# An encoder layer on eight cores: the down projection as seven products of half-size blocks

## The edit

The hidden activations of a quarter are seen as 2x2 blocks (two halves of the hidden features, two halves of the tokens) and the down weights as 2x2 blocks (two halves of the hidden features, two halves of the output features). Seven products of sums of blocks, 32 matmuls each, replace the eight products, 256 matmuls in all, of a quarter. VectorE makes the five sums of hidden blocks in bf16 (`left_sum`), and adds or subtracts the seven results into the rows from PSUM; one result is copied out by ScalarE and spread over rows by GpSimd. The sums of weight blocks are made once, in the first sequence's merge: 16 pieces are loaded in f32, GpSimd makes five sums of each, ScalarE converts the two plain blocks, and a store writes seven bf16 pieces to HBM; the eight casting DMAs of the down weights go. The weights then come as 28 loads of 512 KB a quarter through ten buffers, in place of 8 of 1 MB through five. Three of the four second norms of a quarter move into the next quarter's `up`, or for the first sequence's last quarter into the value tiles of the second sequence. The `up` tiles start at PSUM bank 2 in place of 0; `mix`, `turn_h` and `x_tile` use banks 6 and 7. The table `wfc` is saved in HBM and loaded again for the second sequence, since a sum uses its place.

```diff
+    DOWN = ((0, 0, False, "A"), (2, 1, False, "B"), (4, 2, False, "D"), (0, 6, True, "E"), (2, 5, True, "F"),
+            (4, 3, True, "G"), (0, 4, False, "H"))
...
-        def down(s, tq, half, sub, fc, bk):
-            return pe.matmul(bk[:, :], hidT[:, fc, sub * 128:(sub + 1) * 128],
-                             wdn[s][(8 * tq + 4 * half + fc // 8) % 5][:, fc % 8, :], start=fc == 0, stop=fc == 31)
+        def down(s, tq, p):
+            b0, _, goes_on, reader = DOWN[p]
+            left = (hidT[:, 0:16, 0:256], hidT[:, 16:32, 256:512], sumr if tq == 3 else sumh, hidT[:, 0:16, 0:256],
+                    sumw, hidT[:, 16:32, 0:256], hidT[:, 0:16, 256:512])[p]
+            until = a_e if reader == "A" else d_res
+            bks = [take(("down", s, tq, p, i), (until, (s, tq, reader, i)), b0 + i) for i in range(2)]
+            if p >= 2:
+                pe.wait_ge(d_sum.sem, d_sum.at((s, tq, p)))
+            def run(i, h):
+                n = 28 * tq + 4 * p + h
+                for c in range(4 * h, 4 * h + 4):
+                    if p < 2 and i == 0:
+                        pe.wait_ge(a_sq.sem, a_sq.at((s, tq, 16 * p + c)))
+                    ins = pe.matmul(bks[i][:, :], left[:, c, i * 128:(i + 1) * 128], wdn[s][n % NWDN][:, c % 4, :],
+                                    start=c == 0 and not goes_on, stop=c == 15, skip_group_check=True)
+                if h == 3:
+                    ins.then_inc(down_mm.sem, down_mm.tick((s, tq, p, i)))
+                elif i == 1:
+                    ins.then_inc(down_mm.sem, down_mm.tick((s, n, "chunk")))
+            for k in range(8):
+                i, h = (k // 4, k % 4) if p == 6 else (k % 2, k // 2)
+                n = 28 * tq + 4 * p + h
+                if i == 0:
+                    pe.wait_ge(wdn_in[n % NWDN].sem, wdn_in[n % NWDN].at((s, n)))
+                run(i, h)
+                if k in (3, 7):
+                    yield
...
             for tq in range(4):
                 up(s, tq)
+                t0 = 4 * tq + 4
                 if tq < 3:
...
+                    mix(s, t0, 6)
+                for p in range(7):
+                    for h, _ in enumerate(down(s, tq, p)):
+                        if tq == 3 and s + 1 < NSEQ:
+                            if p < 6:
+                                x_tile(s + 1, 2 * p + h, 6 + h)
+                            else:
+                                x_tile(s + 1, 12 + 2 * h, 6)
+                                x_tile(s + 1, 13 + 2 * h, 7)
+                        elif tq < 3 and h == 0 and p == 3:
+                            mix(s, t0 + 3, 6)
+                        elif tq < 3 and h == 1 and p < 2:
+                            mix(s, t0 + 1 + p, 6)
+                        elif tq < 3 and h == 1 and p < 6:
+                            turn_h(s, t0 + p - 2, 6)
...
+        def raw_blocks(c):
+            act.wait_ge(blk_in[c % 2].sem, blk_in[c % 2].at(c))
+            if c >= 2:
+                act.wait_ge(comb_out[c % 2].sem, comb_out[c % 2].at(c - 2))
+            copy(comb[c % 2][:, 5:7, :], blk[c % 2][:, 0:4:3, :], a_raw, c)
...
+                    if c in (3, 7, 11):
+                        o_out(s - 1, 13 + c // 4)
...
-        def residual(s, tq, half, sub):
-            key = (s, tq, half, sub)
-            z = row[s][(4 * tq + sub) % NROW][:, half * 512:(half + 1) * 512]
-            dve.wait_ge(down_mm.sem, down_mm.at(key))
-            dve.wait_ge(p_ah.sem, p_ah.at((s, 4 * tq + sub)))
-            dve.tensor_tensor(out=z, in0=bank[place[("down",) + key]][:, :], in1=z,
-                              op=ALU.add).then_inc(d_res.sem, d_res.tick(key))
+        def left_sum(s, tq, p):
+            q = {(h, t): hidT[:, 16 * h:16 * h + 16, 256 * t:256 * t + 256] for h in range(2) for t in range(2)}
+            out, a, b, op = {2: (sumr if tq == 3 else sumh, q[0, 0], q[1, 1], ALU.add),
+                             4: (sumw, q[0, 1], q[1, 1], ALU.add),
+                             6: (q[0, 1], q[0, 1], q[0, 0], ALU.subtract),
+                             3: (q[0, 0], q[0, 0], q[1, 0], ALU.add),
+                             5: (q[1, 0], q[1, 0], q[1, 1], ALU.subtract)}[p]
...
+            dve.tensor_tensor(out=out, in0=a, in1=b, op=op).then_inc(d_sum.sem, d_sum.tick((s, tq, p)))
+        def quarter(s, tq, t, n, i):
+            return row[s][(4 * tq + 2 * t + i) % NROW][:, n * 512:(n + 1) * 512]
+        def second_out(s, tq, i):
+            dve.wait_ge(down_mm.sem, down_mm.at((s, tq, 1, i)))
+            dve.wait_ge(a_e.sem, a_e.at((s, tq, "A", i)))
+            dve.tensor_tensor(out=e12[:, i, :], in0=bank[place["down", s, tq, 1, i]][:, :], in1=e12[:, i, :],
+                              op=ALU.add).then_inc(d_res.sem, d_res.tick((s, tq, "B", i)))
+        def third_out(s, tq, i):
+            z = quarter(s, tq, 1, 1, i)
+            dve.wait_ge(down_mm.sem, down_mm.at((s, tq, 2, i)))
+            dve.wait_ge(p_e.sem, p_e.at((s, tq, i, 1)))
+            dve.tensor_tensor(out=z, in0=bank[place["down", s, tq, 2, i]][:, :], in1=z,
+                              op=ALU.add).then_inc(d_res.sem, d_res.tick((s, tq, "D", i)))
+        def off_diagonal_out(s, tq, p, i):
+            t = p - 3
+            zo, zd = quarter(s, tq, t, 1 - t, i), quarter(s, tq, t, t, i)
+            bk = bank[place["down", s, tq, p, i]]
+            dve.wait_ge(down_mm.sem, down_mm.at((s, tq, p, i)))
+            dve.wait_ge(d_res.sem, d_res.at((s, tq, "D", i)))
+            dve.tensor_tensor(out=zo, in0=bk[:, :], in1=zo, op=ALU.add).then_inc(
+                d_res.sem, d_res.tick((s, tq, "EF"[t] + "o", i)))
+            dve.tensor_tensor(out=zd, in0=zd, in1=bk[:, :], op=ALU.subtract).then_inc(
+                d_res.sem, d_res.tick((s, tq, "EF"[t], i)))
...
+                t0 = 4 * tq + 4
+                nxt = s + 1 if tq == 3 and s + 1 < NSEQ else None
+                left_sum(s, tq, 2)
                 if tq < 3:
...
+                    mix(s, t0)
+                left_sum(s, tq, 4)
+                left_sum(s, tq, 6)
+                if tq < 3:
+                    mix(s, t0 + 1)
+                elif nxt is not None:
+                    x_out(nxt, 1)
+                left_sum(s, tq, 3)
+                left_sum(s, tq, 5)
+                for i in range(2):
+                    second_out(s, tq, i)
+                if tq < 3:
+                    mix(s, t0 + 2)
+                    h_out(s, t0)
+                elif nxt is not None:
+                    x_out(nxt, 3)
+                    x_out(nxt, 5)
+                for i in range(2):
+                    third_out(s, tq, i)
+                if tq < 3:
+                    mix(s, t0 + 3)
+                elif nxt is not None:
+                    x_out(nxt, 7)
+                for p in (3, 4):
+                    for i in range(2):
+                        off_diagonal_out(s, tq, p, i)
+                    if tq < 3:
+                        h_out(s, t0 + p - 2)
+                    elif nxt is not None:
+                        x_out(nxt, 2 * p + 3)
+                for i in range(2):
+                    diagonal_out(s, tq, 5, i)
+                if tq < 3:
+                    h_out(s, t0 + 3)
+                o_out(s, 4 * tq)
+                if nxt is not None:
+                    x_out(nxt, 13)
+                    x_out(nxt, 15)
+                elif tq == 3:
+                    o_out(s, 4 * tq + 1)
+                for i in range(2):
+                    diagonal_out(s, tq, 6, i)
+                    if tq == 3 and nxt is None:
+                        o_out(s, 4 * tq + 2 + i)
...
-        casts += [(wdn_s[i], wdn_d[i].rearrange("p c n -> p (c n)"), wdn_cast[i]) for i in range(8)]
...
+        def combine_blocks(c):
+            b11, b12, b21, b22 = (blk[c % 2][:, q, :] for q in range(4))
+            pool.wait_ge(blk_in[c % 2].sem, blk_in[c % 2].at(c))
+            if c >= 2:
+                pool.wait_ge(comb_out[c % 2].sem, comb_out[c % 2].at(c - 2))
+            for n, (a, b, op) in enumerate(((b12, b22, ALU.subtract), (b21, b11, ALU.subtract), (b11, b22, ALU.add),
+                                            (b21, b22, ALU.add), (b11, b12, ALU.add))):
+                pool.tensor_tensor(out=comb[c % 2][:, n, :], in0=a, in1=b, op=op).then_inc(
+                    p_comb.sem, p_comb.tick((c, n)))
...
+        def spread(s, tq, i):
+            pool.wait_ge(d_res.sem, d_res.at((s, tq, "B", i)))
+            for t in range(2):
+                z = row[s][(4 * tq + 2 * t + i) % NROW][:, t * 512:(t + 1) * 512]
+                pool.wait_ge(p_ah.sem, p_ah.at((s, 4 * tq + 2 * t + i)))
+                pool.tensor_tensor(out=z, in0=z, in1=e12[:, i, :], op=ALU.add).then_inc(
+                    p_e.sem, p_e.tick((s, tq, i, t)))
...
+                if s == 0:
+                    for c in range(3 * dc, min(3 * dc + 3, 16)):
+                        combine_blocks(c)
...
         def load_wdn(s, n):
-            if s == 0 and n < 8:
```

(119 more changed lines are left out.)

72 lines of the change are left out of this document (46 added, 26 removed).

## What the kernel has to compute

```python
D_MODEL = 1024; BATCH = 16; SEQ = 2048; D_FF = 4 * D_MODEL
...
def _sq_relu_mlp(x, w_up, b_up, w_down, b_down):
    h = jnp.square(jax.nn.relu(jnp.einsum('bsd,df->bsf', x, w_up) + b_up))
    return jnp.einsum('bsf,fd->bsd', h, w_down) + b_down
...
        mix = _token_mixing(h, rel_bias, w_in[layer], w_fourier_out[layer], w_attn_out[layer], w_out[layer])
        h = _layer_norm(DEEPNORM_ALPHA * h + mix, ln1_g[layer], ln1_b[layer])
        ff = _sq_relu_mlp(h, w_up[layer], b_up[layer], w_down[layer], b_down[layer])
        h = _layer_norm(DEEPNORM_ALPHA * h + ff, ln2_g[layer], ln2_b[layer])
```

## Baseline

| | before |
|---|---|
| time, median of 2 runs | 2173.52 us (2173.37 to 2173.66) |
| the profiled execution | 2172.25 us, span of its slowest core 2170.7 us |
| TensorE matmul (PE) | 2099.4 us busy (97%), 11282 matmuls, granted clock 0.99 |
| VectorE (DVE), ScalarE (ACT), GpSimd (POOL) | 1051.5 us (48%), 725.5 us (33%), 338.1 us (16%) |
| matmuls of the down projection | 2048, 448.4 us busy |
| down weights, 1 MB a load | 64 loads, 5.8 us from issue to landing (median) |
| all DMA of the core | 260.49 MB, mean 120 GB/s |

### One profiled run, no edit

How to read it: one execution, slowest core, us unless ns; L and a number is a source line. 1 busy time by engine, 2 the same in 40 slices (tenths; PEclk the granted TensorE clock), 3 DMA queues, 4 the chain that set the end, 5 groups by cost and what they waited for, 6 DMA issues and landing times.

```text
span 2170.7 us, 33158 instructions; the slowest of 8 cores (2159.1 to 2170.7 us)
## 1 busy us (share of the span) xinstructions
PE 2099.4 (97%) x11282; PEld 1027.4 (47%) x11282; DVE 1051.5 (48%) x1825; ACT 725.5 (33%) x1276; POOL 338.1 (16%) x299
## 2 busy tenths in 40 slices
PE   6999998999999999999999999989999999999997
PEld 3455555444444444444445555544444444444443
DVE  1225777534545545454232377754445454554533
ACT  2545654222332322223124466532223213122220
POOL 2000000000124124041210000000003140322402
PEclk9999999999999999999999999999999999999999
DMA  9855336666662553627831022165114427245241
GB/s 140 155 71 77 64 57 144 136 128 89 119 241 78 185 184 110 240 78 233 178 100 20 11 51 47 28 153 146 22 18 155 180 83 267 93 179 186 107 173 74
DMA packets 63781, 260.49 MB, mean 120 GB/s; under 512 B 9626, under 2 KB 9778, under 8 KB 52028
## 3 DMA queue, kind: packets, MB, share of 16 engines
q1 hardware_dynamic: 45268, 197.29, 26.2%
q0 software_dynamic: 18352, 61.09, 18.8%
HBM read 299.98 MB, written 38.28 MB: 156 GB/s over the span
## 4 chain that ended last, share of the span: by engine, by line
PE 88%; DVE 4%; DMA 3%; issue 2%; ACT 1%; POOL 1%; SPq 0%; DVEq 0%; POOLq 0%; ACTq 0%
PE bank L571 18%; PE bank L566 18%; PE bank L355 16%; PE bank L500 10%; PE bank L343 8%; PE bank L522 5%; PE bank L538 5%; PE bank L439 3%; PE bank L415 2%; DMA rbc<-rden_s 1%; DMA wup<-wup_s 1%; PE bank L469 1%; PE bank L551 1%; DMA xs<-x 1%; DVE st L1019 1%
## 5 line engine op out<-in xcount | busy, mean ns | idle before, releaser
L566 PE MATMUL bank<-h1T,wup 128*128 128x512 bf16 x2048 | 447.3, 381 | 9.9 <-DVE h1T L1052 7.3
L571 PE MATMUL bank<-wdn,hidT 128*128 128x512 bf16 x2048 | 448.4, 379 | 0.9 <-ACT xT L647 0.9
L355 PE MATMUL bank<-xT,wqk 128*128 128x512 bf16 x1536 | 355.9, 380 | 0.5
L566 PEld LDWEIGHTS bank<-h1T,wup 128*128 128x128 bf16 x2048 | 200.7, 98 | 255.0 <-issue 16.8
L571 PEld LDWEIGHTS bank<-wdn,hidT 128*128 128x128 bf16 x2048 | 200.1, 98 | 235.6 <-issue 1.1
L1090 DVE TENSOR_SCALAR rr<-bank,pvec 128x512 f32<-128x512 f32 x256 | 191.1, 750 | 234.7 <-PE bank L566 233.7
L802 ACT ACTIVATE hidT<-rr 128x512 bf16<-128x512 f32 x256 | 161.1, 629 | 274.7 <-DVE rr L1090 274.4
L500 PE MATMUL bank<-xT,wg 128*128 128x512 bf16 x1024 | 231.1, 379 | 0.0
L355 PEld LDWEIGHTS bank<-xT,wqk 128*128 128x128 bf16 x1536 | 141.4, 98 | 174.1 <-issue 16.7
L891 DVE TENSOR_TENSOR acc<-bank,acc 65x512 f32<-65x512 f32 (+2 forms) x154 | 128.8, 871 | 129.7 <-PE bank L439 129.0
L730 ACT ACTIVATE PT<-bank 128x448 bf16<-128x448 f32 (+1 forms) x320 | 164.9, 568 | 39.7 <-PE bank L415 31.7
(11 more groups left out here) (96 smaller groups left out, 1691.1 us busy)
## 6 DMA issues: line engine op xcount, KB each, us to landing
wup<-wup_s SPq DMA_DIRECT2D x128, 512.0 KB, 5.0
wdn<-wdn_s SPq DMA_DIRECT2D x64, 1024.0 KB, 5.8
row<-x SPq DMA_DIRECT2D x32, 512.0 KB, 7.3
out<-row SPq DMA_DIRECT2D x32, 512.0 KB, 2.6
wqk<-wqk POOLq DMA_DIRECT2D x24, 512.0 KB, 6.6
xs<-x POOLq DMA_DIRECT2D x32, 256.0 KB, 8.3
wup_s<-wup POOLq DMA_DIRECT2D x8, 1024.0 KB, 17.1
rbc<-rden_s SPq DMA_DIRECT2D x32, 256.0 KB, 5.2
```

Of the source, the lines that this page charges most:

```text
L355: ins = pe.matmul(bk[:, :], wqk[:, k % 2, which, dc, :], xT[s][:, dc, cs512(tq)], start=dc == 0, stop=dc == 7)
L566: ins = pe.matmul(bk[:, :], wup[:, n % 4, dc, (j % 2) * 128:(j % 2 + 1) * 128], h1T[:, dc, :], start=dc == 0, stop=dc == 7)
L571: return pe.matmul(bk[:, :], hidT[:, fc, sub * 128:(sub + 1) * 128], wdn[s][(8 * tq + 4 * half + fc // 8) % 5][:, fc % 8, :], start=fc == ...
```

## A guess before measuring

The prediction took TensorE to bound the kernel where the change acts. Its terms summed as 2173.5 - 55.3 - 2 + 3 + 10 + 7 = about 2136 us, with 2114 to 2164 us for 8 in 10.

## Measured

Run time went up by 3.8%.

The changed kernel takes 2258.8 us (median; 2247.41 us at the lowest) against 2173.78 us for the kernel before, run on the same chips: the ratio is 1.0384, 95% interval 1.0361 to 1.0407. It is slower by 3.8%, where 2136 us was forecast.

What follows compares the result with a forecast made beforehand.

Steps and rivals of the forecast that it cites:

- loss in the first merge: First merge: about 7.5 us a weight block against one every 6.9 us, 16 blocks some 10 us behind, handed by ScalarE to TensorE.
- GpSimd's own time of 6.3 us a piece: First merge: GpSimd's five sums of a weight block at 1.27 us each make 6.3 us.
- strongest way to a slower kernel: 1 KB stores and GpSimd-VectorE sharing: block 10 us, merge loses 50 us, about 2190 us; over 2% slower 0.04.
- its other part: MLP quarters, in the slower case: VectorE's larger share delays each quarter by 2 us.
- 32 of 256 matmuls a quarter are saved: Down projection: each quarter gives back 32 x 0.216 = 6.9 us, in all 55.3 us over eight quarters.
- VectorE's five sums of 4096 elements: MLP: at most 3.4 us a sum, five a quarter under 17 us, mostly hidden in VectorE's room.
- The end: After the last products: four norms instead of one lie behind the last two products, about 7 us more.
- the waits for up weights: MLP: the short waits for up weights behind the stores go, about 2 us back.
- the prediction's other terms: All but the merge's 10 us: matmuls -55.3 us, up-weight waits -2, waits at stage borders +3, end +7.

## Looking back

### Why the prediction was wrong

**The step that failed.** The prediction put the loss in the first merge at 10 us: a round of one weight piece (load, sums, store) would take about 7.5 us, against the 6.9 us after which ScalarE has room for the next piece between the gates, with the 1 MB load at 5.8 us, the landing time of the old down-weight loads in another stage. The round was mis-sized. In the changed kernel the load landed after 17.9 us and the store of 896 KB after 16.5 us (medians), a round took 13.1 us on average (16 stores, issued from 428 to 626 us) and 16.5 us at its slowest, and the merge grew by 103.3 us, from 180.5 to 283.8 us. By the prediction's own reckoning 16 rounds of 13.1 in place of 6.9 us make 99 us, nearly the measured loss. In the profiled executions the kernel became 77.3 us longer where 37 us less were forecast, a gap of about 115 us: the merge makes 93 us of it, and the last quarter of the first sequence (below) 23 us.

**The main cause, shown.** Making the weight sums in the first merge is what makes the kernel slower. With the sums, their loads and their stores left out, and eight plain casting DMAs in their place, the kernel took 2150.22 us, 1.1% less than the kernel before and 108.6 us less than the changed kernel, and its merge was back at 181.7 us.

**What in it costs, shown in parts.** Written in 7 KB per partition instead of seven pieces of 1 KB, with the same bytes, the store landed in 5.7 us and the merge took 229.9 us: the short pieces cost 54 us, their length and their scattered place in HBM together (not tried apart). With 14 of the 16 loads left out and the 1 KB stores kept, the merge took 243.0 us and the store still needed 13.8 us. With both edits it took about 211 us, and with one sum in five besides about 201 us. The parts do not add up to single prices, since they share the engines and the waits. Of the last 21 us, 16.6 us is one wait for gate weights, whose load GpSimd issued at 436.93 us behind its first sums, where the kernel before issued it at 420.26 us; 3.6 us is slower matmuls at a granted clock of 0.96 against 1.00. That an earlier issue would remove the wait was not tried.

The Trainium skill, "DMA: Bandwidth & Descriptors", Specifications, gives 512 B as the least transfer for line rate. By that rule pieces of 1 KB would be long enough; here the same bytes landed after 16.5 us in scattered pieces of 1 KB and after 5.7 us in contiguous ones of 7 KB, and the measurement decides.

**How the delay reached TensorE.** The prediction named ScalarE, which converts the plain blocks between the gate evictions. ScalarE did stand 167.7 us for pieces, but only 5.8 us of TensorE's waits in this merge ended on it. The prediction missed the other way: GpSimd also issues the gate-weight loads, in one order with its sums, and 82.7 us of TensorE's waits were for those loads, which were issued late and landed after 17.4 us instead of 7.9 us (medians). The two overlap: in the longest case ScalarE stood until 506.8 us and the gate weights came at 512.5 us, so with prompt weights alone TensorE would still have waited for part of it. The prediction also left out the clock: the same matmuls of this merge were busy 14.4 us longer, at a granted clock of 0.83 against 1.00. That GpSimd's own time of 6.3 us a piece lay under the pace of 6.9 us was nearly right (6.8 us measured), and beside the point: both in-order engines stood waiting for pieces from DMA, 167.7 us (ScalarE) and 111.6 us (GpSimd).

**The slower side.** The prediction's strongest way to a slower kernel named the stores in 1 KB pieces, GpSimd sharing with VectorE and a round of 10 us, and gave 2190 us at a chance of 4% for any slowdown over 2%. For the merge it was the right mechanism with too small a size; its other part, 2 us more in each quarter of the MLP, did not come. The sharing was seen too: with fewer loads and contiguous stores TensorE waited 12.8 us for a VectorE that GpSimd's sums held up. The profile before already showed this stage's DMA engines at 60% of their time (columns: window and length in us, busy us of PE, PEld, DVE, ACT, POOL with instructions, granted clock, DMA share, GB/s); the prediction used a landing time from another stage, with other packets.

```profile
470.00:625.00 155.00, 151.33 (x710) 70.05 (x709) 72.03 (x121) 45.29 (x78) 26.05 (x21) 0.99 0.60 127
```

**What held.** 32 of 256 matmuls a quarter are saved at 216 ns, 6.9 us: three quarters of the first MLP became 20.7 us shorter, and the second MLP 28.4 us, where four times 6.9 us were forecast. VectorE's five sums of 4096 elements took 2.29 us each, within the 3.4 us allowed, and made no wait for TensorE of any size in these quarters. The end grew by 7.1 us, from 15.0 to 22.1 us behind the last matmul, where 7 us were forecast: four norms of about 5 us each queue behind the last two products. One small term did not hold: the waits for up weights, forecast to give 2 us back, went from 2.6 to 8.1 us.

**What was missed beside it.** The last quarter of the first sequence grew from 119.7 to 136.1 us instead of shrinking by 6.9 us: the down weights now come as 14 MB instead of 8 while the next sequence's inputs are cast in, and landed in 23.1 us (median) where the second sequence's last quarter had 5.2 us. With three of the next sequence's loads issued later (and one norm ahead of them) the quarter took 125.3 us, 10.8 of the 23 us; the rest stays open. With the weight sums left out the quarter took 136.9 us as well, which is the difference between the 23 us that kernel gained and the 47 us of the prediction's other terms.

### What to carry to other kernels

A landing time holds for the stage, the packet size and the company it was measured in: before a new load and store loop is put into a stage, read that stage's DMA share and count the packets its access pattern makes. A loop over DMA that an in-order engine must serve hands every delay to all that this engine does otherwise, evictions and loads alike. Weight sums that are used by all sequences still cost their making once; here 55 us of saved matmuls, spread over eight quarters, could not pay a preparation of 103 us.

### What was not expected of the hardware

VectorE's add of two SBUF tiles was held by GpSimd far longer than by one of its instructions: 24.87 us, over some 19 sums of 1.2 to 1.3 us with nothing between them but the issue of one DMA, while VectorE's multiply with one operand in PSUM kept its 0.69 us. The Trainium skill, "SBUF — State Buffer", section "SBUF: two separate sides", says that VectorE with two SBUF inputs and GpSimd share a port pair as an exclusive lock, held for the whole instruction. The blocking agrees; by that rule the add could go on after one sum, and the trace shows that it got in only near the end of the row of sums. And with the stores in 1 KB pieces the 16 DMA engines were 98 to 100% busy at 165 to 173 GB/s from 450 to 550 us; with the stores in 7 KB pieces they were 94 and 86% busy at 218 and 245 GB/s.
